# Input projection of a hybrid encoder layer: two units at a time as seven block products

## The chip, the cores and the metric

The kernel runs on one NeuronCore of a Trainium2 chip. The metric is the device time of one execution in microseconds (us), the median of several runs. Its engines work side by side, each on its own queue of instructions in program order: TensorE (PE in the profile; its weight loads are PEld), VectorE (DVE), ScalarE (ACT), GpSimd (POOL) and SyncE (SP), which only issues DMA transfers here. Semaphores order the work between them: an engine that comes to a wait stands still, and so does everything behind it on its queue.

## The reference

One layer of a streaming encoder on 1088 tokens (1024 of a new stream, 64 of a running one) plus 16 meta tokens in front of the new stream, 1104 in all. Model width 1024.

```python
hn = rmsnorm(h, norm_mix_w)
proj = hn @ w_in                      # 1024 x 3584
xt, b_gate, c_gate, q, k, v, g = jnp.split(proj, IN_SPLITS, axis=-1)   # seven parts of 512
ucat = jnp.concatenate([conv_hist.astype(h.dtype), c_gate * xt], axis=1)
conv_y = conv_w[0] * ucat[:, :T] + conv_w[1] * ucat[:, 1:T + 1] + conv_w[2] * ucat[:, 2:]
conv_out = b_gate * conv_y
qh = rotary(heads(q), pos)
kh = rotary(heads(k), pos) * (RET_HEAD_DIM ** -0.5)
o, new_state = retention_seq(qh, kh, vh, ret_state.astype(jnp.float32), lead)
...                                   # group norm of o, times silu(g)
h = h + jnp.concatenate([conv_out, ret_out], axis=-1) @ w_out
f = jnp.square(jax.nn.relu(rmsnorm(h, norm_ffn_w) @ w_up)) @ w_down
return h + f, new_hist, new_state.astype(h.dtype)
```

A final RMSNorm follows. The change touches the line `proj = hn @ w_in` for the six parts other than v, and how the operands of `@ w_out` are made.

## The kernel before

**Precision.** Every large product is made of three passes (`passes`, lines 1731 to 1735): an operand a is kept as a high part and the rest, a_hi and a_lo, and the product is a_hi b_hi + a_hi b_lo + a_lo b_hi. ACT makes the high part by a copy into the rounded type, DVE the low part by a subtraction.

**Stages.** (1) The x stage normalises and transposes nine tiles of 128 tokens into `hn_hi` and `hn_lo` (8 k-slices of 128 x 1104), with the v product (`v_part`) between the transposes on TensorE. (2) The projection, a loop over four heads: each head has six units (k, q, g, xt, c, b), each a column block of 128 of w_in. A unit is made in two halves of four k-slices; in each half the 1104 tokens (1088 or 1090 for some units) go in three groups of 368 columns, each group with its own PSUM bank. The retention of the head (steps kC, kA, UC, UA, sC, sA, oC, oA, kB, tC, UB, tA, sB, oB, tB) is put between these groups on TensorE by the table `AFTER`; each step writes PSUM bank 6 or 7 in turn, and ACT or DVE takes it. (3) `w_out`, in which the eight k-slices in the order `KORDER` go first over three token tiles (the trio), then over one tile at a time. (4) the FFN, sixteen groups; its up products are already made as seven block products (Strassen's scheme in Winograd's form) over 768 tokens, with 320 tokens done directly, and its down products too. The operands of the up products are sums of token blocks made by POOL (`pair_parts`) in three pieces, stored to DRAM (`xt_parts`) and loaded again (`load_xt`).

**Order in the projection.** SP loads a half of a unit's weights (`load_in`, line 511) into one of two slots when the split of the half before is done. ACT scales it with the norm weight and makes the high part at once (`split_in`, line 671), DVE the low part (line 1130). DVE takes k and q with a rotation (`rotary`, four operations a group, lines 1175 to 1179), multiplies c into u, runs the convolution (`conv`) and multiplies b; ACT takes g (with Silu) and xt. When a part of the mixed rows (conv_out or ret_out) is ready, ACT copies its high part into `mid_hi` and DVE its low part into `mid_lo` (`mix_lo`, line 1210), so that all but the last ones are split long before w_out. The semaphores are `w_split` (weights ready), `proj_done` (a group done by TensorE), `proj_dve` and `proj_act` (a group taken).

Of the kernel before, what the change touches and what calls it, by code (L numbers as in the profile page):

```python
# [66 lines left out]

UNITS = [("k", 3 * DC + DC, CGX), ("q", 3 * DC, CGQ), ("g", 3 * DC + 3 * DC, CGQ),
         ("xt", 0, CGC), ("c", 2 * DC, CGC), ("b", DC, CGQ)]
V_OFF = 3 * DC + 2 * DC  # L70
NU = len(UNITS)
HALVES = 2 * NU
# [7 lines left out]
ACT_UNITS = ["g", "xt"]  # L80
DVE_UNITS = ["k", "q", "c", "b"]
MIX_PARTS = ["tC", "tA", "tB", 0, 1, 2]
KORDER = [4, 5, 6, 7, 0, 1, 2, 3]
# [79 lines left out]
def build(nc, x_prompt, x_sample, state_conv, state_ret, meta_tokens, norm_mix_w, w_in, conv_w, ret_gn_w,  # L163
# [3 lines left out]
    with ctx:  # L167
# [12 lines left out]
        xt_dram = nc.dram_tensor("xt_parts", [4, P, 4, SB], F32, kind="Internal").ap()  # L180

        r1 = region(36864 + 28672 + 2 * SLOTS * 2048)
        hn_hi = sb("hn_hi", [P, KT, TH], r1, F32R)
        hn_lo = sb("hn_lo", [P, KT, TH], r1 + KT * TH * 4, F32R)
        wo_hi = sb("wo_hi", [P, KT, D], r1, F32R)
        wo_lo = sb("wo_lo", [P, KT, D], r1 + KT * TH * 4, F32R)
# [17 lines left out]
        ws_hi = sb("ws_hi", [P, 2, 4, P], r_fh + 5 * 2048, F32R)  # L204
        ws_lo = sb("ws_lo", [P, 2, 4, P], r_fh + 7 * 2048, F32R)
        raw = sb("raw", [P, 4, 512], r_fl + 5 * 2048)
        assert r1 + 2 * KT * TH * 4 <= r_fh + 5 * 2048
# [7 lines left out]
        r_norm = r_fl  # L215
        norm_row = sb("norm_row", [KT, P], r_norm)
        kd = sb("kd", [P, 4, HD], r_norm)
        kdC = sb("kdC", [P, 2, HD], r_norm + 2048)
        s_in = sb("s_in", [P, HD], r_norm + 3072)
        s_new = sb("s_new", [P, HD], r_norm + 3584)  # L220
        r2 = region(KT * (TP + TY) * 4)
        v_all = sb("v_all", [P, HEADS, TILES, HD], r2)
        xr = sb("xr", [P, 4, D], r2 + HEADS * TP * 4)
        wv_hi = sb("wv_hi", [P, KT, 512], r2 + KT * TP * 4, F32R)
        wv_lo = sb("wv_lo", [P, KT, 512], r2 + KT * TP * 4 + KT * 2048, F32R)
        wv_raw = sb("wv_raw", [P, KT, 512], r2 + KT * TP * 4 + KT * 2048)
# [3 lines left out]
        place["at"] = r_fl + 4096  # L230
        sm = sb("sm", [P, 4, P], region(2048))
        on = sb("on", [P, 4, HD], region(2048))
        rot = sb("rot", [P, BLK], region(BLK * 4))
        hc = sb("hc", [P, NCONST], region(NCONST * 4))
        assert place["at"] <= r_fl + 5 * 2048

# [22 lines left out]
        y = sb("y", [P, TY], region(TY * 4))  # L259
# [4 lines left out]
        vg = sb("vg", [P, TY], region(TY * 4))  # L264
# [42 lines left out]
        w_hi = sem("w_hi")  # L307
        w_split = sem("w_split")
        w_used = sem("w_used")
        proj_done = sem("proj_done")  # L310
        proj_act = sem("proj_act")
        proj_dve = sem("proj_dve")
# [69 lines left out]
        NX = 12  # L382
# [38 lines left out]
        H_OUT = HALVES * HEADS  # L421
        def raw_slot(n):

            m = n - H_OUT
            s = (m + 2) % 4
            return s, m // 4 + (H_OUT // 2 if s < 2 else 0)
# [73 lines left out]
        def _(sp):  # L500
# [52 lines left out]
            with sp.Fori(1, HEADS) as i:  # L553
                iteration(i, False)
# [1612 lines left out]
```

## Time and profile before

| | us |
|---|---|
| median of 3 runs | 1194.86 (1194.04 to 1195.35) |
| the profiled execution | 1194.73 |
| its span, first to last instruction | 1193.0 |

| engine | busy us | share of the span | instructions |
|---|---|---|---|
| PE | 1182.7 | 99% | 6491 |
| PEld | 1086.1 | 91% | 6491 |
| DVE | 874.5 | 73% | 1682 |
| ACT | 527.3 | 44% | 1192 |
| POOL | 291.1 | 24% | 222 |

The profile is one execution. Busy time is time in which an engine works on an instruction; matmuls overlap one another (a matmul of 368 columns is shown with 0.33 us and the next one starts 0.17 us after it), so a stretch of TensorE is timed by the starts of its matmuls and not by their durations. The granted clock is the share of full speed at which the matmul array ran. In a row of the timeline the first number is the start and the second the time from the first start to the last end of the merged instructions (x4 is four in a row).

### The profile page before, as it was taken

The numbers are of one execution on the slowest core, as the hardware profiler recorded it, in microseconds if no ns is written. First come the engines' busy times: TensorE is split into PE (matmuls) and PEld (weight loads), VectorE is DVE, ScalarE is ACT, GpSimd is POOL, SyncE is SP. The second block draws the span as 40 slices with busy tenths as digits, with TensorE's granted clock in tenths as the row PEclk, the third lists the DMA queues.
The fourth block names the chain that finished last, engine by engine and source line by source line (L and its number), as shares of the span: only waits on it lengthen the run. The fifth ranks groups of instructions, "written<-read, shape, count | busy, mean of one in ns | idle before, by whom it ended". The sixth has DMA issues, their size and how long they took to land.

```text
span 1193.0 us, 20709 instructions
## 1 busy us (share of the span) xinstructions
PE 1182.7 (99%) x6491; PEld 1086.1 (91%) x6491; DVE 874.5 (73%) x1682; ACT 527.3 (44%) x1192; POOL 291.1 (24%) x222
## 2 busy tenths in 40 slices
PE   9999999999999999999999999999999999999998
PEld 6899999999999888889889889989988988998996
DVE  5336665665665555389988898898898889889877
ACT  6424324333333332365345345435534534543556
POOL 0000000000000025443534333343353433334313
PEclk9999999999999999999999999999999999999999
DMA  7011111111111632240210121021021012112104
GB/s 267 25 28 45 39 40 46 42 46 29 48 37 55 203 116 71 76 154 18 71 62 26 53 62 47 32 70 53 18 70 61 24 56 62 45 35 70 62 27 151
DMA packets 92287, 75.82 MB, mean 64 GB/s; under 512 B 9672, under 2 KB 75728, under 8 KB 92256
## 3 DMA queue, kind: packets, MB, share of 16 engines
q1 hardware_dynamic: 92112, 75.18, 20.3%
q8 instruction: 16, 0.26, 0.1%
q10 hardware_dynamic: 144, 0.26, 0.1%
q14 instruction: 15, 0.12, 0.0%
HBM read 67.29 MB, written 8.13 MB: 63 GB/s over the span
## 4 chain that ended last, share of the span: by engine, by line
PE 94%; issue 2%; DVE 1%; DMA 1%; POOL 1%; ACT 1%; SPq 0%; POOLq 0%; DVEq 0%; ACTq 0%
PE pp L1733 29%; PE pp L1735 29%; PE pp L1734 29%; PE pp L1739 2%; PE pp L1740 1%; PE pp L1930 1%; PE pp L1859 1%; PE pp L1870 1%; PE pp L1852 1%; PE pp L1869 1%; PE pp L1750 0%; DVE h L1454 0%; DMA wv_raw<-in_w_in 0%; DMA fo_flat<-in_w_up 0%; PE pp L1876 0%
## 5 line engine op out<-in xcount | busy, mean ns | idle before, releaser
L1454 DVE TENSOR_TENSOR h<-pp,h 128x512 f32<-128x512 f32 x420 | 267.8, 682 | 6.0 <-PE pp L1735 5.9
L1733 PE MATMUL pp<-hn_hi,ws_hi 128*128 128x368 f32 (+2 forms) x576 | 191.8, 333 | 0.0
L1735 PE MATMUL pp<-hn_hi,ws_lo 128*128 128x368 f32 (+2 forms) x576 | 188.9, 328 | 0.0
L1734 PE MATMUL pp<-hn_lo,ws_hi 128*128 128x368 f32 (+2 forms) x576 | 188.9, 328 | 0.0
L1733 PE MATMUL pp<-do_hi,fo_hi 128*128 128x512 f32 x452 | 177.1, 392 | 1.1 <-DVE fo_lo L1447 1.1
L1734 PE MATMUL pp<-do_lo,fo_hi 128*128 128x512 f32 x452 | 176.4, 390 | 0.0
L1735 PE MATMUL pp<-do_hi,fo_lo 128*128 128x512 f32 x452 | 176.3, 390 | 0.0
L1735 PE MATMUL pp<-mid_hi,fo_lo 128*128 128x384 f32 (+1 forms) x528 | 170.0, 322 | 0.0
L1733 PE MATMUL pp<-mid_hi,fo_hi 128*128 128x384 f32 (+1 forms) x528 | 170.0, 322 | 0.0
L1734 PE MATMUL pp<-mid_lo,fo_hi 128*128 128x384 f32 (+1 forms) x528 | 169.9, 322 | 0.0
L862 ACT ACTIVATE fo_hi<-fo_flat 128x512 fp32r<-128x512 f32 x124 | 75.7, 624 | 115.8 <-POOL fo_flat L1699 63.4
L1658 POOL TENSOR_TENSOR fo_hraw<-mid_hi,mid_lo 128x512 f32<-128x512 f32 x9 | 11.4, 1291 | 456.9 <-DVE mid_lo L1391 451.3
L1403 DVE TENSOR_TENSOR fo_lo<-fo_flat,fo_hi 128x512 fp32r<-128x512 f32 x124 | 109.8, 907 | 4.1 <-ACT fo_hi L862 3.5
L1733 PEld LDWEIGHTS pp<-hn_hi,ws_hi 128*128 128x128 f32 x576 | 108.2, 188 | 0.2
L1734 PEld LDWEIGHTS pp<-hn_lo,ws_hi 128*128 128x128 f32 x576 | 108.3, 188 | 0.0
L1735 PEld LDWEIGHTS pp<-hn_hi,ws_lo 128*128 128x128 f32 x576 | 108.1, 188 | 0.0
L1733 PEld LDWEIGHTS pp<-do_hi,fo_hi 128*128 128x128 f32 x452 | 84.8, 188 | 21.9 <-issue 2.7
L1735 PEld LDWEIGHTS pp<-do_hi,fo_lo 128*128 128x128 f32 x452 | 84.9, 188 | 18.1
L1734 PEld LDWEIGHTS pp<-do_lo,fo_hi 128*128 128x128 f32 x452 | 84.9, 188 | 16.9
L1733 PEld LDWEIGHTS pp<-mid_hi,fo_hi 128*128 128x128 f32 x528 | 99.1, 188 | 0.8
L1734 PEld LDWEIGHTS pp<-mid_lo,fo_hi 128*128 128x128 f32 x528 | 99.1, 188 | 0.6
L1735 PEld LDWEIGHTS pp<-mid_hi,fo_lo 128*128 128x128 f32 x528 | 99.1, 188 | 0.0
(243 smaller groups left out, 2206.7 us busy)
## 6 DMA issues: line engine op xcount, KB each, us to landing
fo_flat<-in_w_up SPq DMA_DIRECT2D x64, 256.0 KB, 2.8
do_raw<-in_w_down SPq DMA_DIRECT2D x49, 256.0 KB, 3.2
raw<-in_w_in SPq DMA_DIRECT2D x48, 256.0 KB, 2.9
xr<-in_x_prompt SPq DMA_DIRECT2D x8, 512.0 KB, 6.3
raw<-in_w_out SPq DMA_DIRECT2D x16, 256.0 KB, 3.1
do_hraw<-in_w_down SPq DMA_DIRECT2D x15, 256.0 KB, 2.5
xt_parts<-fo_hraw SPq DMA_DIRECT2D x9, 256.0 KB, 3.2
xt_raw<-xt_parts SPq DMA_DIRECT2D x3, 768.0 KB, 7.9
```

What stands on the lines that cost most here:

```text
L862: act.activation(fo_hi[:, at, :], fo_raw[:, at, :], ACT.Copy).then_inc(ww_hi, 1)
L1403: dve.tensor_tensor(fo_lo[:, at, :], fo_raw[:, at, :], fo_hi[:, at, :].bitcast(F32), ALU.subtract).then_inc(ww_ready, 1)
L1454: dve.tensor_tensor(h_part(p, q), bank_of(p, q)[:, :], h_part(p, q), ALU.add).then_inc(dve_add, 1)
L1733: pe.matmul(out, a_hi, b_hi, start=start, stop=False, skip_group_check=again)
L1734: pe.matmul(out, a_hi, b_lo, start=False, stop=False, skip_group_check=again)
L1735: return pe.matmul(out, a_lo, b_hi, start=False, stop=stop, skip_group_check=again)
L1739: pe.matmul(out, a_hi_lo, b_hi, start=start, stop=False)
L1740: return pe.matmul(out, a_hi_lo, b_lo, start=False, stop=stop)
L1852: last = pe.matmul(out[:, c * HD:(c + 1) * HD], kd[:, c, :], v(c0 + c), start=True, stop=True)
L1859: last = pe.matmul(out[:, c * P:(c + 1) * P], kT[:, at:at + P], qT[:, at:at + P], start=True, stop=True)
L1869: pe.matmul(out[:, c * HD:(c + 1) * HD], sm[:, c, :], v(c0 + c), start=True, stop=False)
L1870: last = pe.matmul(out[:, c * HD:(c + 1) * HD], qT[:, at:at + P], st[:, (c0 + c) % 5, :], start=False, stop=True)
```

## The change

The six units of a head are taken in three runs of two: k and q, g and xt, c and b. In a run, the weights of both units over both halves of the k dimension make a 2 x 2 block matrix (A11, A12 for the first unit, A21, A22 for the second), and the first 768 tokens a 2 x 2 block matrix of token blocks (B11, B12, B21, B22: two times 384 tokens, two halves of k). The product is made of seven block products P1 to P7 of 4 k-slices x 384 columns in place of eight, from the weight sums S1 to S4 and the token sums T1 to T4. The other 336, 322 or 320 tokens are made directly (D0, D1). The order on TensorE is D0, P1, P2, D1, P6, P5, P7, P3, P4.

- **Token sums**: POOL makes them from `hn_hi` and `hn_lo` in three pieces (`token_parts`) during the v stage, four stores to DRAM for each; SP loads T1 and then, when v is done, T2, weight part A22, T3 and T4. ACT and DVE split them.
- **Weights**: ACT scales a part in place (`w_scaled`) and then copies the high part (`w_high`); POOL makes the four sums (`weight_sums`); DVE makes eight low parts (`w_low`), most of them over the raw part, so that a part that a sum still needs waits for that sum.
- **PSUM**: C11, C22 and C12 are each a sum of two banks' contents: ACT copies P1, P6 and P5 out as taps, DVE adds (`block_sum`).
- **Takings**: the evictions of k, q, c and b stay on DVE, g and xt on ACT, now by block.
- **Mixed rows** stay unsplit in `mid` until the end; after the last head ACT and DVE split them one k-slice at a time (`mid_high`, `mid_low`) beside w_out's weights. `KORDER` is 0, 1, 2, 4, 5, 6, 7, 3.
- **The retention steps** stand in 14 places instead of 9, all in runs 1 and 2.
- A new memory map for all of it.

The core of the diff:

```diff
+BLOCKS = ["D0", "P1", "P2", "D1", "P6", "P5", "P7", "P3", "P4"]
+I_SUM = ["S3", "S1", "S2", "S4"]
+I_HI = ["A11", "A12", "A21", "S3", "A22", "S1", "S2", "S4"]
+I_LO = ["A11", "A12", "A21", "A22", "S2", "S1", "S3", "S4"]
...
-AFTER = {(1, 2): ["kC", "kA"], (1, 4): ["UC", "UA"], (2, 2): ["sC", "sA"], (2, 4): ["oC", "oA"],
-         (3, 2): ["kB", "tC"], (3, 4): ["UB", "tA"], (3, 5): ["sB"], (4, 1): ["oB"], (4, 5): ["tB"]}
+AFTER = {(1, "D0"): ["kC"], (1, "P1"): ["kA"], (1, "P2"): ["UC"], (1, "D1"): ["UA"], (1, "P6"): ["sC"], (1, "P5"): ["sA", "oC"],
+         (1, "P7"): ["oA"], (1, "P4"): ["kB"], (2, "D0"): ["tC"], (2, "P1"): ["UB"], (2, "P2"): ["tA"], (2, "D1"): ["sB"],
+         (2, "P6"): ["oB"], (2, "P3"): ["tB"]}
...
+            sp.wait_ge(hpart_out, 64 * PIECES)
...
+            load_tx("T1")
+            sp.wait_ge(v_done, XTILES)
+            load_tx("T2")
+            load_in(0, 0, "A22")
+            load_tx("T3")
+            load_tx("T4")
...
+            def run(i, r, last):
+                sp.wait_ge(in_sum, summed(i, r, "C11"))
...
+                    load_next(i, r, "A11")
...
+                sp.wait_ge(iw_sum, n_part(I_SUM, i, r, "S4"))
...
+                    load_next(i, r, "A12")
...
+                sp.wait_ge(blk_done, blk(i, r, "D1"))
...
+                    load_next(i, r, "A21")
...
+                    sp.wait_ge(blk_done, blk(i, r, "P4"))
+                    load_next(i, r, "A22")
```

ACT's queue in a run:

```diff
+                w_high(i, r, "S3")
+                if first and r == 0:
+                    tx_high("T1")
+                w_scaled(i, r, "A22")
+                w_high(i, r, "A22")
...
+                w_high(i, r, "S1")
+                if first and r == 0:
+                    tx_high("T2")
+                take_tap(i, r, "P1")
+                w_high(i, r, "S2")
+                steps("P1")
+                w_high(i, r, "S4")
...
+                if more:
+                    w_next(i, r, "A11")
+                    w_next(i, r, "A12")
...
+                take_tap(i, r, "P6")
+                if more:
+                    w_next(i, r, "A21")
...
+                if r == 2:
+                    steps("P6")
+                take_tap(i, r, "P5")
+                if r == 2:
+                    tap0(i, 0)
```

DVE's queue in a run, and after the last one:

```diff
+            def w_low(i, r, name):
+
+                dve.wait_ge(iw_hi, n_part(I_HI, i, r, name))
+                uses = {"A21": "S1", "A22": "S2", "S3": "S2", "S2": "S4"}
...
+                w_low(i, r, "A21")
+                if first and r == 0:
+                    tx_low("T1", 1)
+                if r != 1:
+                    evict(i, "kxc"[r], "D0")
+                steps("D0")
+                if first and r == 0:
+                    tx_low("T2", 2)
+                w_low(i, r, "A22")
+                steps("P1")
+                block_sum(i, r, "C11")
+                w_low(i, r, "S2")
+                if r != 1:
+                    evict(i, "kxc"[r], "C11")
+                steps("P2")
+                w_low(i, r, "S1")
+                if r == 0:
+                    evict(i, "q", "D1")
+                steps("D1")
+                w_low(i, r, "S3")
+                w_low(i, r, "S4")
+                if first and r == 0:
+                    tx_low("T3", 3)
+                if more:
+                    w_low_next(i, r, "A11")
...
+                block_sum(i, r, "C22")
...
+                if r == 2:
+                    evict(i, "c", "C12")
+                    steps("P3")
+                    if last:
+                        conv(i, 0)
+                    evict(i, "b", "C21")
+                    conv(i, 1)
+                    evict(i, "b", "C22")
+                    conv(i, 2)
+                    evict(i, "b", "D1")
...
+            mid_low(1)
+            for n in range(1, KT):
+                split_out(2 * n)
+                split_out(2 * n + 1)
+                if n >= 2:
+                    mid_low(n)
```

What TensorE waits for before a block, beyond the weight parts:

```diff
+                elif name == "P6":
+                    pe.wait_ge(in_tap, tapped(i, r, "P1"))
+                    pe.wait_ge(tx_ready, 2)
+                elif name == "P7":
+                    pe.wait_ge(in_tap, tapped(i, r, "P6"))
+                    pe.wait_ge(tx_ready, 3)
+                elif name == "P3":
+                    pe.wait_ge(in_tap, tapped(i, r, "P5"))
+                elif name == "P4":
+                    pe.wait_ge(in_sum, summed(i, r, "C22"))
+                    pe.wait_ge(tx_ready, 4)
...
+                pe.wait_ge(wo_ready, 2 * i + 2)
+                pe.wait_ge(mix_ready, i + 1)
```

## Rows read from the trace of the kernel before

**Rows 1.** Waits of TensorE: who for whom, us in total, times, longest.

```profile
PE pp L1757 <- DVE on L1144: 2.3, 1, 2.3
PE pp L1733 <- DVE fo_lo L1447: 1.1, 3, 0.5
```

**Rows 2.** Stretches of the projection: length, busy us by engine, clock; first head and sum.

```profile
core 0: us, PE busy (x) PEld busy (x) DVE busy (x) ACT busy (x) POOL busy (x), PEclk, DMA share, GB/s
66.09:148.00 81.91, 81.91 (x525) 81.81 (x524) 47.15 (x146) 28.11 (x71) 0.00 (x0) 1.00 0.13 36
...
sum 327.63, PE 327.63 PEld 327.26 DVE 198.69 ACT 116.85 POOL 0.00; mean PE 81.91 PEld 81.81 DVE 49.67 ACT 29.21 POOL 0.00
```

**Rows 3.** Timeline of TensorE: start, length; matmuls of 368, 512, 320 and 384.

```profile
114.80 0.33 PE L1733 MATMUL pp<-hn_hi,ws_hi 128*128 128x368 f32 x1
...
115.80 0.33 PE L1733 MATMUL pp<-hn_hi,ws_hi 128*128 128x368 f32 x1
...
409.62 0.39 PE L1734 MATMUL pp<-wo_lo,mid_hi 128*128 128x512 f32 x1
...
410.98 0.39 PE L1734 MATMUL pp<-wo_lo,mid_hi 128*128 128x512 f32 x1
...
543.54 0.30 PE L1733 MATMUL pp<-mid_hi,fo_hi 128*128 128x320 f32 x1
...
547.05 0.34 PE L1733 MATMUL pp<-mid_hi,fo_hi 128*128 128x384 f32 x1
...
549.14 0.33 PE L1733 MATMUL pp<-mid_hi,fo_hi 128*128 128x384 f32 x1
```

**Rows 4.** Timeline of DVE in the x stage, the low parts of tile 3.

```profile
22.59 1.29 DVE L1156 TENSOR_TENSOR hn_lo<-pp,hn_hi 128x512 fp32r<-128x512 f32 x2 [1.64 <-ACT hn_hi L689]
```

**Rows 5.** Timeline of POOL, two pieces of the FFN's token sums.

```profile
441.25 3.79 POOL L1658 TENSOR_TENSOR fo_hraw<-mid_hi,mid_lo 128x512 f32<-128x512 f32 x3 [438.85 <-DVE mid_lo L1391]
445.00 2.27 POOL L1658 TENSOR_TENSOR fo_flat<-mid_hi,mid_lo 128x512 f32<-128x512 f32 x1
...
452.12 1.29 POOL L1666 TENSOR_TENSOR fo_flat<-fo_flat,fo_hraw 128x512 f32<-128x512 f32 x1
458.97 3.78 POOL L1658 TENSOR_TENSOR fo_hraw<-mid_hi,mid_lo 128x512 f32<-128x512 f32 x3 [5.55 <-DMA xt_parts<-fo_flat]
...
469.20 1.30 POOL L1666 TENSOR_TENSOR fo_flat<-fo_flat,fo_hraw 128x512 f32<-128x512 f32 x1
```

**Rows 6.** DMA issues: KB each, us from issue to landing (median, or least, median, most).

```profile
raw<-in_w_in SPq DMA_DIRECT2D x48, 256.0 KB, 2.9
...
mid_lo_raw<-xt_parts SPq DMA_DIRECT2D x1, 768.0 KB, 6.3
...
DMA to landing us min/median/max: 6.5/7.9/9.2
```

**Rows 7.** Timeline of ACT and DVE: the split of two 768 KB token parts.

```profile
512.09 2.85 ACT L946 ACTIVATE xt_hi<-xt_raw 128x1536 fp32r<-128x1536 f32 x2
...
515.17 3.42 DVE L1473 TENSOR_TENSOR xt_lo<-xt_raw,xt_hi 128x1536 fp32r<-128x1536 f32 x2
```

**Rows 8.** Scaling, high and low parts, one rotary and a POOL sum.

```profile
160.32 1.28 ACT L671 ACTIVATE ws_hi<-raw,norm_col 128x128 fp32r<-128x128 f32 x4 [4.73 <-PE pp L1735]
...
L798 ACT ACTIVATE wo_hi<-raw 128x512 fp32r<-128x512 f32 x16 | 9.8, 628 | 6.8 <-DMA raw<-in_w_out 6.5
...
L1316 DVE TENSOR_TENSOR wo_lo<-raw,wo_hi 128x512 fp32r<-128x512 f32 x16 | 10.8, 690 | 5.6 <-ACT wo_hi L798 5.4
...
156.68 0.54 DVE L1175 TENSOR_TENSOR kT<-pp,cos_t 128x368 f32<-128x368 f32 x1
...
158.81 0.53 DVE L1175 TENSOR_TENSOR kT<-pp,cos_t 128x368 f32<-128x368 f32 x1
...
532.88 1.30 POOL L1695 TENSOR_TENSOR fo_flat<-fo_flat 128x512 f32<-128x512 f32 x1 [6.42 <-PE pp L1735]
```

**Rows 9.** Timeline of DVE and ACT: normalisation of oB, first and last part, table load.

```profile
210.01 0.89 DVE L1280 BATCH_NORM_STATS2 bn<-pp 128x6 f32<-128x128 f32 x4 [3.40 <-PE pp L1870]
...
212.73 1.37 DVE L1299 TENSOR_SCALAR on<-pp,gs,small 128x128 f32<-128x128 f32 x4
...
205.45 1.28 ACT L772 ACT_TABLE_LOAD   x1
```

**Rows 10.** Timeline of DVE beside POOL's add at 445.00.

```profile
446.04 3.47 DVE L1403 TENSOR_TENSOR fo_lo<-fo_flat,fo_hi 128x512 fp32r<-128x512 f32 x2
```

More of the change, by code:

```diff
@@ L544, in _ @@
             load_x(3)
-            load_in(0, 0)
-            load_in(0, 1)
+            for name in ("A11", "A12", "A21"):
+                load_in(0, 0, name)
             for t in range(4, XTILES):
@@ L565, in _, with iteration @@
+            def iteration(i, last):
+                head_loads(i)
+                for r in range(RUNS):
+                    run(i, r, last and r + 1 == RUNS)
+            with sp.Fori(0, HEADS - 1) as i:
+                iteration(i, False)
+            iteration(HEADS - 1, True)
+            for m in range(4, 2 * KT):
+                sp.wait_ge(wo_ready, m - 3)
                 load_out(m)
-            sp.wait_ge(mix_ready, len(MIX_PARTS) * HEADS)
+            sp.wait_ge(ev_dve, NX + NX * HEADS)
@@ L1235, in take_unit @@
[L1235 to L1249 removed]
+                    dve.tensor_tensor(vm(i, col, n), bank[:, 0:n], vm(i, col, n), ALU.mult).then_inc(ev_dve, 1)
@@ L1340, in _, with iteration @@
+            def iteration(i, first, last):
+                for r in range(RUNS):
+                    run(i, r, first, last)
+            LINKS = 36
             start = chain["n"]
-            with dve.Fori(0, HEADS - 1) as i:
-                chain["base"] = i * LINKS
-                iteration(i, False)
+            iteration(0, True, False)
             assert chain["n"] == start + LINKS, chain["n"] - start
+            with dve.Fori(1, HEADS - 1) as i:
+                chain["base"] = (i - 1) * LINKS
+                iteration(i, False, False)
@@ new lines, in direct @@
+            def direct(i, r, name):
+                un = 2 * r + (name == "D1")
+                out = ps[IN_BANK[name]][:, 0:width(un)]
+                for kk in range(KT):
+                    part = f"A{un % 2 + 1}{kk // 4 + 1}"
+                    if kk % 4 == 0:
+                        pe.wait_ge(iw_ready, n_part(I_LO, i, r, part))
+                    k = kk % 4 * P
+                    last = passes(out, i_hi[part][:, k:k + P], i_lo[part][:, k:k + P], hn_hi[:, kk, DIRECT:DIRECT + width(un)],
+                                  hn_lo[:, kk, DIRECT:DIRECT + width(un)], start=kk == 0, stop=kk == KT - 1)
+                last.then_inc(blk_done, 1)
@@ new lines, in product @@
+            def product(i, r, name):
+                part, tokens = UP_OPERANDS[name]
+                pe.wait_ge(iw_ready, n_part(I_LO, i, r, part))
+                if name == "P1":
+                    pe.wait_ge(v_taken, XTILES)
+                elif name == "P6":
[9 more added lines that the diff above has]
+                    pe.wait_ge(tx_ready, 4)
+                out = ps[IN_BANK[name]][:, 0:SB]
+                for k in range(4):
+                    last = passes(out, i_hi[part][:, k * P:(k + 1) * P], i_lo[part][:, k * P:(k + 1) * P],
+                                  tx_part(tokens, False)[:, k, :], tx_part(tokens, True)[:, k, :],
+                                  start=k == 0 and name in IN_OPENS, stop=k == 3, again=name not in IN_OPENS)
+                last.then_inc(blk_done, 1)
```

733 lines of the change are left out of this document (450 added, 283 removed).

## The prediction

> **What bounds the kernel now.** I read the waits first. TensorE waited for another engine for about 4 us in the whole execution; the longest single wait after its first matmul is 0.5 us [rows 1]. So a saving in TensorE's instructions counts in full, and every new wait of TensorE counts in full too. Then I read the stage windows: the projection is the stretch from 66.09 to 393.72, 327.63 us, four heads of 81.91 us each, with TensorE busy in all of it, DVE busy for 49.67 us of a head, ACT for 29.21 and POOL for nothing [rows 2]. DVE and ACT have room, but the room says nothing about when their results come. The question is therefore which chain (DMA, ACT, POOL, DVE) ends later than TensorE wants it.
>
> **What is removed.** Per pair of units and for 768 tokens, 8 block products become 7. Column count per head and pass: before 6548 x 8 k-slices; after, the direct tokens cost 1940 x 8 and the products 3 x 7 x 4 x 384. With three passes and four heads that is 628,608 against 573,312 columns, 55,296 fewer, in 144 fewer matmuls. Price of a column: 24 matmuls of 320 take 547.05 - 543.54 = 3.51 us, 0.1463 us each, and 12 of 384 take 549.14 - 547.05 = 2.09 us, 0.1742 us each, so 0.436 ns a column and 6.8 ns a matmul besides; 368 columns take 1.00 / 6 = 0.167 us, which fits [rows 3]. Gain: 55,296 x 0.436 ns + 144 x 6.8 ns = 24.1 + 1.0 = 25.1 us. The retention steps stand in 14 places instead of 9; at about 0.08 us a place (an estimate, between nothing and one matmul of 0.17 us) 20 more places give back 1.6 us, 0 to 3. **Term 1: -23.5 us** (-25 to -21), a head of 76.0 us without waits.
>
> **The start.** TensorE reaches D0 of the first head at 66.1, needs A21 after D0, P1 and P2 (3.7 + 2.1 + 2.1 us) at 73.9, and A22 at 75.7 [rows 2, 3]. A22 is loaded by SP behind the wait for all token pieces and behind the loads of T1 and T2. The pieces: the first may start when tile 3 of hn_lo is ready, at 23.9 [rows 4]. The same eight POOL operations take 453.4 - 441.25 = 12.2 us and then 470.5 - 459.0 = 11.5 us, and POOL then waits 5.55 us for the stores [rows 5]. Three pieces with their stores: 23.9 + 12.2 + 5.6 + 11.5 + 5.6 + 11.4 + 5.6, about 75.5. A 768 KB piece lands in 6.3 us alone, and the next ones about 1.9 us apart (6.5, 7.9 and 9.2 us after issues 0.45 us apart) [rows 6]. T1 lands at 81.7, T2 at 83, A22 at 84, T3 at 85.5, T4 at 87.
> ACT then: T1 (1.47 us) 83.2; A22 scaled (1.28) 85.2, high part (0.63) 85.9; POOL's S1 86.5; S1 high 87.1; T2 88.6; tap of P1 89.1; S2 and S4 high 90.4; T3 91.9 [rows 7, 8]. DVE's queue begins with A21 low, and that waits for S1 because it overwrites its raw operand; behind it are T1, k.D0, T2 and A22 low, which the products need. A21 low 87.1, T1 low (1.75) 88.9, k.D0 (2.0, a rotary of 368 is 2.13) 90.9, T2 92.6, A22 low (0.69) 93.3 [rows 7, 8]. So D1 ends at 95.1. DVE goes on without rest through C11, S2, k.C11, S1, q.D1, S3, S4 and T3 to 102.1; P7 can start only then. ACT meanwhile takes the next A11, A12, the tap of P6, A21, T4 and the tap of P5 to 105.0; P3 waits for that, and P4 ends at 109.3. Without waits it is 87.9. **Term 2: +21.4 us**, and 0.3 us where the three first weight parts on ACT (three times 1.9 us in place of 2.4) delay the taking of v. The bounds: A22 at the place where its data lands and T2 at once behind it would give 15 us; slower stores and POOL against DVE 24 us.
>
> **The steady run k, q.** One chain: P4 of the run before ends; A22 loaded (0.3 + 2.9) and scaled 4.6; S1 on POOL (1.3) 6.0; A21 low 6.7; k.D0 8.7; A22 low 9.3; C11 (0.6) 9.9; only now SP may load the next A11: 12.9; ACT scales and takes A11 and A12, 1.95 us each, 16.8; tap of P6 17.3, behind both of them on ACT. TensorE would start P7 at 15.6 and starts at 17.4; P3 waits for the tap of P5 behind A21, 0.4 more [rows 3, 6, 8]. 2.25 us a head; in head 0 it lies within term 2. **Term 3: 3 x 2.3 = +6.9 us.** Between 0 (DVE rest of the previous head in time, DMA at its quickest) and 3.5 a head (below).
>
> **The run g, xt** has the retention steps between its blocks (some 5 us of TensorE more), which cover the same chain: next to nothing. **The run c, b:** the root for oB stands on ACT behind the tap of P6 and the next A21, with a table load of 1.28 us; oB's normalisation (0.89 + 1.37 + 1.8 of small operations) then ends 5.7 us after oB, then the first conv part (1.2) and C22, for which P4 waits [rows 9]. By my dates P3 begins 0.3 and P4 0.6 us late. **Term 4: +3.0 us** for heads 0 to 2 (0 to 6).
>
> **The end.** The split of mixed rows, formerly spread over the heads, stands at the end. Counted from the end of P4, DVE has c.C12, tB, a conv part, b.C21, two more conv parts, b.C22, b.D1, then mid_low(1) (about 1.3 us for 1024) and split_out(2) and (3), 0.69 each; these end at +9.1. TensorE's first k-slice is 18 matmuls of 0.227 us, 4.1 us [rows 3, 8]. It waits **+5.1 us** (term 5, 3 to 7) before the second; after that DVE needs 2.7 us a slice against 4.1 and stays ahead.
>
> **The sum**, against the profiled execution's 1194.73 us: -23.5 + 21.7 + 6.9 + 3.0 + 5.1 = +13.2, so 1207.9 us; the median of the runs shown is 0.13 us higher: 1208.0 us. Later stages keep their work and only shift: w_out and h loads are issued well before their use.
>
> **What is hidden.** DVE's work per head rises from 49.7 to about 60 us, under 76. w_in loads are as many as before; 3 MB of token parts move through DRAM once, beside the v stage. SP's head loads wait for b.D1, 4.7 us into the next head, with the next A11 load behind them, which is not due until 9.9. The new POOL sums: 12 x 4 x 1.3 us, in no one's way unless the two engines disturb each other.
>
> **Rivals.**
> (a) Faster. The start is shorter: if the stores take 3.2 us instead of 5.6, and POOL 1.27 us an operation, the loads start near 68, the start costs 13 us; and the chains of terms 3 and 4 fit into TensorE's time. Then -23.5 + 13.5 + 0 + 0 + 5 = -5, 1190. The point from which it is faster: terms 2 to 5 together under 23.5 us. For it speaks that each chain of terms 3 and 4 is late by less than a tenth of its length; against it, that POOL's 5.55 us is a measured wait and that DVE's order is fixed.
> (b) No change or little: only terms 3 and 4 are absent: +3.3, 1198.
> (c) POOL and DVE disturb each other. Two fo_lo operations (two SBUF operands) took 3.47 us instead of 1.38 beside POOL's add, which took 2.27 instead of 1.3 [rows 5, 10]. In each run A21 low, A22 low and S2 low lie beside POOL's sums: 0.6 us each on the chain of term 3, in head 0 on term 2 too. 3 x 1.5 + 2 + 2 = +8, 1216.
> The Trainium skill (GPSIMD Engine Reference, Specifications) says that POOL shares its SBUF interface with VectorE and that instructions with two SBUF inputs contend; by that rule the sums with a PSUM operand stay as they are.
> (d) The matmul clock. It is 1.00 in every stretch of the trace of before [rows 2], but TensorE never stands still there. After standing near 13 us at D1, it could resume at the lower of its two levels, 1.2 GHz instead of 2.4. D1's second half, P6 and P5 (1.8 + 2.1 + 2.1 us) would double; P7 waits for T3 until 102.1 anyway, so of 6.0 us at most 3.1 show: 1211.
> The Trainium skill (TensorE: Matmul & The Clock Gate, Part 1) says that an idle array falls to half rate and comes back only after sustained work; no run here shows it yet.
>
> **Chances.** The forecast with its neighbours (1200 to 1213) 0.50; (c) and (d), above 1213 or near it, 0.16; between 1197.3 and 1200, 0.05; (b) within the bound 0.12; (a) 0.17. I leave a tenth out on each side: 1190 to 1219. What a measurement can tell here is about 0.2%, 2.4 us: faster 0.17, same 0.12, slower 0.71.
>
> **What would show it.** In the profile after: TensorE idle near 74 to 93 for tile A21 and A22 low parts, then short idles before P7 and P3; blocks of 12 matmuls in 2.09 us; per head about 79 us; in heads 1 to 3 an idle of 2 us before P7 of the first pair, released by ACT; an idle of 5 us one k-slice into the w_out stage, released by DVE's wo_lo. The prediction is wrong if the loads of T1 start before 70 us, if C11 of the steady run is done before 8 us after its start, or if the end shows no idle.

## The result: slower by 1.65%

The changed kernel takes **1214.16 us** (median of 4 runs, 1213.27 to 1215.25) against 1194.45 us for the kernel before on the same chip (4 runs): ratio 1.0165, 95% interval 1.0147 to 1.0183. The forecast was 1208.0 us with 1190 to 1219 around it, so the sign and the range held and the centre was 6 us too low. The profiled execution has a span of 1213.5 us against 1193.0 before, 20.5 us more; all sums below are made on these two.

First the four heads, the windows of the changed kernel (columns as in [rows 2]):

```profile
66.39:166.74 100.35, 81.85 (x489) 79.43 (x488) 62.74 (x129) 50.62 (x109) 21.38 (x15) 0.90 0.24 77
166.74:248.74 82.00, 77.39 (x489) 75.35 (x489) 58.78 (x136) 44.72 (x106) 16.02 (x12) 1.00 0.15 42
...
330.62:409.04 78.42, 76.48 (x489) 75.35 (x489) 58.04 (x136) 42.42 (x94) 14.84 (x11) 1.00 0.18 54
sum 342.65, PE 313.10 PEld 305.39 DVE 238.13 ACT 182.56 POOL 68.26; mean PE 78.27 PEld 76.35 DVE 59.53 ACT 45.64 POOL 17.07
```

Each head took 81.91 us before, with TensorE busy throughout [rows 2]. Now TensorE is busy for 77.39 us of a middle head, but the two middle heads are no shorter, the last one is 3.5 us shorter and the first one 18.4 us longer. The stage as a whole is 15.0 us longer. Who holds TensorE up, in the table of its waits (who for whom; us in total, times, longest), where [rows 1] had 1.1 us after the first matmul:

```profile
PE pp L2057 <- DVE i_lo_A L1338: 17.8, 5, 12.6
PE pp L2057 <- ACT i_raw_S L882: 7.1, 7, 1.6
PE pp L2057 <- DVE wo_lo L1538: 3.9, 1, 3.9
PE pp L2057 <- DVE pp L1436: 3.3, 3, 1.2
```

The timeline of TensorE gives their places: start, length, instruction, and the idle time before it with its releaser. They are D1 of the first run (its two halves), P7 of the pair k, q and P3 and P4 of the pair c, b in the second head, and the second k-slice of w_out:

```profile
87.10 0.64 PE L2057 MATMUL pp<-hn_hi,i_hi_A 128*128 128x320 f32 x1 [12.61 <-DVE i_lo_A L1338]
...
94.11 0.64 PE L2057 MATMUL pp<-hn_hi,i_hi_A 128*128 128x320 f32 x1 [3.44 <-DVE i_lo_A L1338]
...
185.13 0.44 PE L2057 MATMUL pp<-tx_hi_T,i_hi_S 128*128 128x384 f32 x1 [1.62 <-ACT i_raw_S L882]
...
242.56 0.44 PE L2057 MATMUL pp<-hn_hi,i_hi_S 128*128 128x384 f32 x1 [0.91 <-ACT i_raw_S L882]
...
246.53 0.45 PE L2057 MATMUL pp<-tx_hi_T,i_hi_A 128*128 128x384 f32 x1 [1.19 <-DVE pp L1436]
...
417.20 0.50 PE L2057 MATMUL pp<-wo_hi,mid_hi 128*128 128x512 f32 x1 [3.88 <-DVE wo_lo L1538]
```

Two more views. Windows around the two long idles (columns as before, the last but two is the granted clock), and POOL beside DVE at the start of a pair:

```profile
66.39:74.49 8.10, 8.10 (x49) 7.76 (x47) 0.00 (x0) 1.23 (x2) 3.34 (x3) 1.00 0.48 132
...
86.00:100.00 14.00, 9.46 (x32) 9.06 (x33) 13.81 (x20) 6.46 (x12) 2.04 (x2) 0.50 0.21 57
...
102.00:109.78 7.78, 7.49 (x43) 7.07 (x42) 5.89 (x9) 4.05 (x8) 2.73 (x1) 1.00 0.00 0
...
417.20:424.00 6.80, 6.80 (x23) 5.46 (x24) 5.45 (x9) 3.97 (x6) 0.00 (x0) 0.75 0.66 224
```

```profile
171.52 1.30 POOL L1979 TENSOR_TENSOR i_raw_S<-i_raw_A,i_raw_A 128x512 f32<-128x512 f32 x1 [10.23 <-ACT i_raw_A L789]
172.77 1.30 POOL L1982 TENSOR_TENSOR i_raw_S<-i_raw_A,i_raw_S 128x512 f32<-128x512 f32 x1
174.22 1.56 POOL L1985 TENSOR_TENSOR i_raw_S<-i_raw_A,i_raw_S 128x512 f32<-128x512 f32 x1
...
172.85 1.77 DVE L1338 TENSOR_TENSOR i_lo_A<-i_raw_A,i_hi_A 128x512 fp32r<-128x512 f32 x1 [1.61 <-POOL i_raw_S L1979]
...
175.58 0.50 DVE L1396 TENSOR_TENSOR rot<-pp,sin_t 64x336 f32<-64x336 f32 x1
...
176.54 0.68 DVE L1338 TENSOR_TENSOR i_lo_A<-i_raw_A,i_hi_A 128x512 fp32r<-128x512 f32 x1
...
227.32 1.54 POOL L1985 TENSOR_TENSOR i_raw_S<-i_raw_A,i_raw_S 128x512 f32<-128x512 f32 x1
...
228.37 1.04 DVE L1338 TENSOR_TENSOR i_lo_A<-i_raw_A,i_hi_A 128x512 fp32r<-128x512 f32 x1
```

The low part of A21 takes 1.77 us where the same operation takes 0.68 five instructions later. The difference is not a general slowing: it started 0.08 us after POOL's sum of S2, which ran to 174.07, and ended at 174.62, 0.55 us behind that. The low part of A22 in the pair c, b (228.37) met the last 0.49 us of POOL's S4, which ran to 228.86, and ended at 229.41, again 0.55 us behind. So the delay is what was left of POOL's sum, not a share of it. The rotary operations, which read one operand from PSUM, keep their 0.50 us.

### The profile page after: what moved, and what is told of

Its sections match the earlier page's. It is cut to its first block, busy times and chain, and to the rows that moved or that the text cites. A ratio compares the mean times of both kernels' runs of the same rounds, so it can differ in the third digit from the quotient of the medians.

```text
span 1213.5 us, 21009 instructions
## 1 busy us (share of the span) xinstructions
PE 1169.8 (96%) x6347; PEld 1065.2 (88%) x6347; DVE 917.0 (76%) x1630; ACT 601.6 (50%) x1320; POOL 390.2 (32%) x294
## 4 chain that ended last, share of the span: by engine, by line
PE 73%; DVE 7%; DMA 5%; ACT 5%; issue 4%; POOL 4%; SPq 1%; DVEq 0%; ACTq 0%; POOLq 0%
PE pp L2057 23%; PE pp L2059 22%; PE pp L2058 22%; DMA i_raw_A<-in_w_in 4%; ACT i_raw_A L789 3%; PE pp L2063 2%; PE pp L2064 2%; DMA tx_parts<-kT 1%; POOL qT L1962 1%; POOL kT L1962 1%; DVE i_lo_A L1338 1%; POOL i_raw_S L1979 1%; PE pp L2270 1%; DVE on L1526 1%; DVE mid L1472 1%
## 5 line engine op out<-in xcount | busy, mean ns | idle before, releaser
L2057 PE MATMUL pp<-hn_hi,i_hi_A 128*128 128x320 f32 (+3 forms) x288 | 96.7, 336 | 17.8 <-DVE i_lo_A L1338 17.8
L1688 DVE TENSOR_TENSOR fo_lo<-fo_flat,fo_hi 128x512 fp32r<-128x512 f32 x124 | 100.0, 827 | 7.4 <-ACT fo_hi L1065 7.4
L789 ACT ACTIVATE i_raw_A<-i_raw_A,norm_col 128x128 f32<-128x128 f32 x192 | 61.2, 392 | 73.2 <-DMA i_raw_A<-in_w_in 73.1
L2058 PE MATMUL pp<-hn_lo,i_hi_A 128*128 128x320 f32 (+3 forms) x288 | 93.4, 324 | 0.0
L1732 DVE TENSOR_TENSOR fo_lo<-fo_flat,fo_hi 128x512 fp32r<-128x512 f32 x109 | 79.0, 726 | 18.6 <-PE pp L2059 15.6
L1715 DVE TENSOR_TENSOR do_lo<-do_raw,do_hi 128x512 fp32r<-128x512 f32 x109 | 80.9, 769 | 12.9 <-ACT do_hi L1087 6.6
L1338 DVE TENSOR_TENSOR i_lo_A<-i_raw_A,i_hi_A 128x512 fp32r<-128x512 f32 x24 | 33.4, 1403 | 56.4 <-POOL i_raw_S L1979 56.4
L2057 PEld LDWEIGHTS pp<-hn_hi,i_hi_A 128*128 128x128 f32 x288 | 55.4, 192 | 20.0 <-DVE i_lo_A L1338 19.8
```

Source lines behind the costliest of these rows:

```text
L789: last = act.activation(part, part, ACT.Copy, scale=norm_col[:, half + k:half + k + 1])
L1338: dve.tensor_tensor(i_lo[name][:, :], i_raw[name][:, :], i_hi[name][:, :].bitcast(F32), ALU.subtract).then_inc(iw_ready, 1)
L1688: dve.tensor_tensor(fo_lo[:, at, :], fo_raw[:, at, :], fo_hi[:, at, :].bitcast(F32), ALU.subtract).then_inc(ww_ready, 1)
L1715: dve.tensor_tensor(do_lo[:, i, :], do_raw[:, i, :], do_hi[:, i, :].bitcast(F32), ALU.subtract).then_inc(d_ready, 1)
L1732: dve.tensor_tensor(fo_lo[:, at, :], fo_raw[:, i, :], fo_hi[:, i, :].bitcast(F32), ALU.subtract).then_inc(f_ready, 1)
L2057: pe.matmul(out, a_hi, b_hi, start=start, stop=False, skip_group_check=again)
```

## The experiments

All times are medians; the changed kernel is 1214.16 us, the kernel before 1194.45 to 1195.28 in every comparison.

**1. Is the start a matter of when A22 is loaded?**

```diff
-            for name in ("A11", "A12", "A21"):
+            for name in I_RAW:
                 load_in(0, 0, name)
...
             load_tx("T2")
-            load_in(0, 0, "A22")
...
                 w_low(i, r, "A21")
                 if first and r == 0:
-                    tx_low("T1", 1)
+                    dve.wait_ge(hpart_out, 64 * PIECES)
...
                 w_low(i, r, "S4")
                 if first and r == 0:
+                    tx_low("T1", 1)
+                    tx_low("T2", 2)
                     tx_low("T3", 3)
```

DVE's new wait is there because k.D0 overwrites buffers from which the last piece is stored.

> A22 of the first run is loaded with the first three parts, ahead of the token pieces; the splits of T1, T2 and T3 stand behind the weight parts on ACT and on DVE. My theory (the start is a chain of loads, ACT and DVE, with A22 and T1 in its middle): POOL's S1 ends near 71, A21 low 72, k.D0 waits for the last store to 76.8, A22 low 77.5, D1 ends near 79.5, T1 is ready near 85, T3 low near 89, run 0 of head 0 ends at 96 to 98 instead of 109.8; in all 12 to 13 us less than the changed kernel: 1201.5. Rival (the lower matmul clock is what makes the start dear, and it comes back late whatever stands before): TensorE still stands still for 6 us, so D1, P6 and P5 run at the lower level, the end of run 0 is near 101, and 9 us are saved: 1205. Rival (the chain is set by the token pieces' loads alone, A22 is hidden behind T1): under 4 us saved, above 1210.

Measured: 1205.94 us, 8.2 less than the changed kernel (ratio to before 1.0093, 1.0076 to 1.0109); in the traces the projection alone is 10.7 us shorter. The 12.61 us before D1 and the 3.44 us inside it shrank to 0.43 and 1.06, but a new idle stood before P6, and run 0 ended at 101.05 instead of 109.78. DVE's timeline shows why:

```profile
84.73 1.75 DVE L1345 TENSOR_TENSOR hn_lo<-hn_raw,hn_hi 128x1536 fp32r<-128x1536 f32 x1
86.40 3.42 DVE L1345 TENSOR_TENSOR tx_lo_T<-tx_raw_T,tx_hi_T 128x1536 fp32r<-128x1536 f32 x2
```

I had put the low parts of T1 to T3 behind two rotaries and four weight parts, so T2 low, which P6 needs, came at 88.1 and TensorE waited 8.4 us for it. And behind that wait the clock counted: P6 took 3.97 us and P5 2.50 instead of 2.09 each, 2.3 us together, with nothing else late to hide it. The chain theory holds (data moved, and the idle with it), but its size does not; the clock rival had the end of run 0 (101) and the saving (9) nearly right.

**2. Are the short waits ACT's queue?**

```diff
                     w_next(i, r, "A11")
-                    w_next(i, r, "A12")
...
                 take_tap(i, r, "P6")
-                if more:
-                    w_next(i, r, "A21")
...
+                if more:
+                    w_next(i, r, "A12")
...
                 take_tap(i, r, "P5")
+                if more:
+                    w_next(i, r, "A21")
```

> On ACT the tap of P6 stands ahead of the next A12, and the tap of P5 ahead of the next A21, in every run. My theory (terms 3 and 4: TensorE waits for taps that stand in ACT's queue behind weight parts): the waits for the tap of P6 before P7 (1.6 us in heads 1 to 3) and for the tap of P5 before P3 (0.3 to 0.9 us), and the wait of DVE for the root of oB, go away; A12 and A21 are half a microsecond later, which no one notices. 3 x 1.7 + 3 x 2 + 1 = 8 to 12 us less than the changed kernel: 1202 to 1206. Rival (contention of POOL and DVE makes the chain late, and the tap is only what ended last): the waits pass to DVE's A22 low, S2 low or C22, and under 4 us are saved: 1210 to 1213.

Measured: 1208.28 us, 5.9 less (1.0110, 1.0093 to 1.0127). In the profiled executions the heads are 97.73, 79.86, 79.70 and 77.29 us, 8.1 less in all, but the stretch behind the projection, which the edit doesn't touch, is 1.5 us longer. No wait for a tap is left in TensorE's table; the wait before P4 of the pair c, b grew from 1.2 to 1.7 us, because DVE's first conv part, ahead of C22, waited for the conv tap that ACT now made behind A21. So the queue theory holds for what it named. Its size does not: 5.9 us is under the 8 to 12 expected and above the rival's 4. A part passed on to the next operation in the same queue.

**3. Is the idle at the end DVE's order?**
```diff
                     evict(i, "b", "C21")
+                    if last:
+                        mid_low(1)
+                        split_out(2)
+                        split_out(3)
                     conv(i, 1)
...
-            mid_low(1)
-            for n in range(1, KT):
+            for n in range(2, KT):
```

> In the last run of the last head, DVE takes the low part of slice 1 of mid and the splits 2 and 3 of w_out directly behind b.C21, ahead of two conv parts, b.C22 and b.D1. My theory (term 5 is DVE's queue): the splits end 4.5 us after P4 instead of 8.1, so the idle of 3.9 us one k-slice into w_out shrinks to 0.3; the matmuls behind it, which ran at a granted clock of 0.75 in the 6 us from 418 to 424, run at full rate; DVE is then late for slice 2 by about 1 us. 3.5 to 4 us less than the changed kernel: 1210.5. Rival (the clock falls for another reason, or the wait passes on whole to slice 2): at most 1.5 us less, 1212.7 or more.

Measured: 1214.34 us, no change (1.0164, 1.0147 to 1.0181). The idle before the second k-slice went, and DVE was late for the third:

```profile
418.04 0.47 PE L2059 MATMUL pp<-wo_hi,mid_hi 128*128 128x512 f32 x1 [1.89 <-DVE mid_lo L1545]
```

The clock fell behind it again, to a mean of 0.74 over 419 to 425: 1.2 GHz at first and 2.4 after. My expectation failed and the rival was right: two conv parts and two evictions moved behind two splits push the next two splits back. The work has to be spread between the slices.

**4. Did the fallen clock cost anything at the start?**

```diff
+                        if first and r == 0 and name == "D1":
+                            for n in range(66):
+                                pe.matmul(ps[6][:, 0:384], hn_hi[:, 0, 0:P], hn_hi[:, 0, 0:384], start=True, stop=True)
                         bank_free(i, r, name)
```

> Ahead of D1 of the first run TensorE multiplies tokens by tokens 66 times (384 columns, 0.174 us each at the full rate, 11.5 us in all) into a bank that nobody reads then; this fills the wait for A22, and nothing is left out of the kernel. Theory of the clock (the array runs at the lower level from about 80 to 100 only because it stood still): the granted clock stays at 1.00 through 74 to 100, D1's second half and P6 take half as long, P6 ends 2 to 3.5 us earlier, and with P7 held by T3 low until about 102 in any case, 2 to 4 us are saved: 1210 to 1212. Rival (the clock falls for the load or the power of the stretch, not for the rest): the granted clock is low there in this kernel too, and the time is the same within 1 us, or longer.

Measured: 1216.27 us (1.0176, 1.0159 to 1.0193), 2.1 more than the changed kernel with overlapping intervals. In the traces the projection is 0.5 us shorter and the untouched stretch behind it 2.9 us longer, so the difference isn't from the start. The windows:

```profile
74.00:88.00 14.00, 12.50 (x73) 12.21 (x72) 2.70 (x2) 6.21 (x10) 3.98 (x3) 1.00 0.71 254
88.00:100.00 12.00, 7.04 (x33) 6.79 (x32) 11.81 (x19) 4.31 (x10) 0.10 (x1) 0.72 0.23 65
```

With the matmuls in between the clock stayed at 1.00 to 88, so the fall there follows from the standing still. But D1 then ran its first half quickly and waited 4.96 us instead of 3.44 for A22 low, and P4 of run 0 ended at 109.92 instead of 109.78: DVE's queue sets that date at either clock. T3 low, for which P7 waits, was done at 102.65 against 102.72. I had allowed the clock up to 3.1 us there; in this kernel it cost nothing. Where no later result was due (experiment 1) the fall cost 2.3 us.

**5. What do POOL's sums cost?** Each sum is made on 8 columns and the other 504 are filled with zeros, so this kernel leaves the weight sums out and its output is not the layer's. One of the four:

```diff
-                pool.tensor_tensor(w["S1"], w["A21"], w["A22"], ALU.add).then_inc(iw_sum, 1)
+                pool.tensor_tensor(w["S1"][:, 0:8], w["A21"][:, 0:8], w["A22"][:, 0:8], ALU.add)
+                pool.memset(w["S1"][:, 8:512], 0.0).then_inc(iw_sum, 1)
```

> POOL's four weight sums of a run are made on 8 columns only and the other 504 are filled with zeros, which reads nothing; so the sums of the weights are left out, and all other work and all waits stay. Theory of contention (rival c: two-operand sums of POOL slow DVE's two-operand subtractions, 1.77 and 1.04 us for A21 and A22 low in one run instead of 0.69): DVE's low parts all take 0.69, and with POOL's pass shorter too (1.3 us to under 1 us each) the chain of every run gains 1 to 2.5 us, the waits before P7 and P3 go to 0, 8 to 12 us less than the changed kernel: 1202 to 1206. Theory of the queue (ACT's order holds the taps back whatever DVE does): A12 and A21 on ACT are set by loads that follow C11, so only the chain S1, A21 low, C11 is shorter, by 0.5 to 1 us, and 2 to 5 us are saved: 1209 to 1212.

Measured: 1201.80 us, 12.4 less (1.0058, 1.0042 to 1.0073), at the far end of what the contention theory gave. A sum with its fill now takes some 0.7 us, and DVE:

```profile
166.67 0.69 DVE L1338 TENSOR_TENSOR i_lo_A<-i_raw_A,i_hi_A 128x512 fp32r<-128x512 f32 x1 [0.89 <-POOL i_raw_S L1981]
```

The middle heads are 77.81 and 77.99 us, 4.2 and 3.9 less. The waits lie where a chain through POOL and DVE (S1, A21 low, k.D0, A22 low, C11, the next A11) meets a tap standing in ACT's queue behind that A11 and A12. So both edits work on the same waits: this one brings a middle head to 77.8 us with the queues as they were, and experiment 8 to 77.9 with the sums as they were, by the order of the queues alone. The two halves of this edit, shorter sums (0.6 us earlier) and no blocking (1.1 us), are not separated by it.

**6. Is the store between the pieces what makes the loads late?**
```diff
+                h_parts = [h_first, h_second][n % 2]
...
-                if n:
-                    pool.wait_ge(hpart_out, 64 * n)
+                if n == 2:
+                    pool.wait_ge(hpart_out[0], 64)
```

h_first is the old four buffers, h_second those of the four weight sums, each with its own counter of stores.

> The second of the three token pieces is made in the four buffers of the weight sums, free then, instead of in qT and kT, so POOL doesn't wait for a store between pieces (it waited 5.6 and 5.5 us). My theory (the loads of T1, T2 and A22 are as late as POOL and the stores make them, and the rest of the start follows them): the pieces end at 59.6 instead of 68.5, T1 is loaded at 66 instead of 74.8, and everything up to the end of run 0 is 8 to 9 us earlier: 1205.5. Rival (DVE's and ACT's queues set the end of run 0 by themselves): under 4 us saved, 1210 or more.

Measured: 1204.56 us, 9.6 less (1.0083, 1.0067 to 1.0098), 1 us more than expected. POOL went from the first piece to the second and third without a wait; T1 was loaded at 63.00 instead of 74.84 (DMA issue on SP), and run 0 ended at 99.75, 10.0 us earlier.

**7. All repairs together.** Experiments 1, 2 and 6; the first conv tap ahead of A21 on ACT and the first conv part behind c.C12 and tB on DVE; and the end spread:

```diff
+                    conv(i, 0)
+                    evict(i, "b", "C21")
                     if last:
-                        conv(i, 0)
-                    evict(i, "b", "C21")
+                        mid_low(1)
+                        split_out(2)
+                        split_out(3)
                     conv(i, 1)
+                    if last:
+                        split_out(4)
+                        split_out(5)
+                        mid_low(2)
                     evict(i, "b", "C22")
+                    if last:
+                        split_out(6)
+                        split_out(7)
+                        mid_low(3)
                     conv(i, 2)
```

> All repairs together: A22 loaded early with the token splits behind the weight parts; the second piece in its own buffers; the taps ahead of A12 and A21 on ACT, the first conv tap ahead of A21 too and DVE's first conv part behind C22 and C12; and at the end the low parts of slices 1 to 3 spread between the last conv parts. My theory (the waits of terms 2 to 5 are queue orders and one buffer, TensorE's own work is less by some 19 to 23 us): D1 of the first run starts without a long wait, run 0 ends at 88 to 92 instead of 109.8 (-18 to -21), the taps give 8 to 11, the end 3.5 to 5: 1178 to 1184, faster than the kernel before by about 1.1%. Rival (TensorE's gain is smaller than counted, or contention grows as the engines are packed): 1185 to 1193. It falls if it isn't under 1192.

Measured: 1187.09 us, ratio to before **0.9934** (0.9921 to 0.9948): faster than the kernel before, by 0.66% where I had expected 1.1%. The time lies in the rival's range, 1185 to 1193. What is missing is in the main one line of the table of waits:

```profile
PE pp L2069 <- DVE tx_lo_T L1350: 7.2, 1, 7.2
```

The stretch from the first w_out matmul to TensorE's last is 795.1 us against 793.8 before and 799.0 changed, so the spread order at the end did what moving it at one place had not (798.1 in experiment 3).

**8. That last wait.** The high parts on ACT are moved in the same way.

```diff
                 w_low(i, r, "S2")
+                if first and r == 0:
+                    tx_low("T1", 1)
+                    tx_low("T2", 2)
+                    w_low(i, r, "S1")
+                    w_low(i, r, "S3")
+                    tx_low("T3", 3)
+                    evict(i, "k", "C11")
                     evict(i, "q", "D1")
...
```

> The kernel with all repairs, in which TensorE still waited 7.2 us before P6 of the first run, now with the token splits as their data land: on ACT T1 behind S1, T2 behind S2, T3 behind S4; on DVE T1 and T2 behind S2 low, then S1, S3 and T3, and k.C11 and q.D1 behind these. My theory (that wait was DVE's queue, not the loads, which were there by 75): P6 starts near 80 instead of 86, P4 of run 0 ends near 90.5 instead of 98.2, and TensorE no longer stands still long enough for its clock to fall: 7 to 8 us less than with all repairs before, 1179 to 1181. Rival (the loads or ACT's high parts hold it): 2 to 4 us less, 1183 to 1185.

Measured: 1182.79 us, ratio **0.9900** (0.9883 to 0.9916), 4.3 less than in experiment 7 instead of 7 to 8. P6 began at 79.26, as expected, but P3 and P4 then waited for a weight part and for C22 from the same queue, 1.05 and 1.40 us. T4 low, ahead of C22, took 2.85 us instead of 1.75: it had started at 87.24 beside POOL's next sum, which ran to 88.47. The granted clock was 1.00 in all four heads. The heads:

```profile
66.37:147.55 81.18, 76.75 (x489) 75.42 (x488) 61.59 (x128) 50.77 (x109) 16.61 (x12) 1.00 0.23 70
147.55:225.47 77.92, 76.66 (x490) 75.42 (x490) 58.29 (x137) 44.73 (x106) 16.13 (x12) 1.00 0.16 44
...
sum 314.27, PE 306.42 PEld 301.70 DVE 238.07 ACT 182.99 POOL 63.82; mean PE 76.60 PEld 75.42 DVE 59.52 ACT 45.75 POOL 15.96
```

This is the measure of what the change saves in TensorE: 306.42 us busy against 327.63 [rows 2].

**9. Can the blocking be stepped round?** One more wait: POOL makes S2 only when A21 low is done.

```diff
                 pool.wait_ge(in_sum, summed(i, r - 1, "C12"))
+                pool.wait_ge(iw_ready, n_part(I_LO, i, r, "A21"))
```

> The changed kernel with one more wait: POOL makes S2 only after DVE has made the low part of A21, so POOL's work keeps its length and only the overlap goes. Theory of contention (it is the overlap that stretches A21 low from 0.69 to 1.77 us): A21 low takes 0.69 again in every run, k.D0, A22 low and C11 come 1 us earlier, the wait before P7 of the first pair falls from 1.6 to about 0.6 and those of the third run by 0.5 each: 3 to 6 us less than the changed kernel, 1208 to 1211. Rival (POOL's 1.3 us a sum is what counts, for S2 and S4 are then late by 0.7 us more, and S2 low or S4 low ends last): no change within 1.5 us, or slower.

Measured: 1212.96 us (1.0153, 1.0136 to 1.0170), 1.2 less: within the rival's bound. A21 low did take 0.69 us, but in the pair k, q POOL's S4 slid under A22 low, and that was held instead:

```profile
172.94 1.56 POOL L1986 TENSOR_TENSOR i_raw_S<-i_raw_A,i_raw_S 128x512 f32<-128x512 f32 x1
...
170.66 0.69 DVE L1338 TENSOR_TENSOR i_lo_A<-i_raw_A,i_hi_A 128x512 fp32r<-128x512 f32 x1 [1.62 <-POOL i_raw_S L1979]
...
173.27 1.78 DVE L1338 TENSOR_TENSOR i_lo_A<-i_raw_A,i_hi_A 128x512 fp32r<-128x512 f32 x1
```

S4 ended at 174.50 and A22 low at 175.05, again 0.55 us behind it. So this run doesn't show the overlap to be cheap; it shows that one wait only moves it, in this pair. The wait inside D1 is 0.71 us there instead of 0.57 and the one before P7 1.56 instead of 1.62.

**10.** The same wait in the kernel of experiment 8, with the diff of experiment 9.

> The two edits together: token splits as their data land, and POOL's S2 behind DVE's A21 low. If the overlap costs on the chain here too: the wait of 0.6 us inside D1 and that of 0.3 us before P7 go in heads 1 to 3, 2 to 3 us less than with the token splits alone. Otherwise the same within 1 us.

Measured: 1183.30 us (0.9906, 0.9890 to 0.9923), the same. The wait inside D1 grew from 0.6 to 1.1 to 1.5 us: the second of the two outcomes.

## Why the prediction was right, and where its sizes were off

Against the 76.6 us that TensorE needs for a head (experiment 8), the 20.5 us divide as follows:

| step | forecast | measured | from |
|---|---|---|---|
| 1 TensorE's work | -23.5 | -21.2 | 306.42 - 327.63 |
| 2 start, with the first head's share of 4 | +22.7 | +24.1 | 100.35 - 76.6, and 0.3 before |
| 3 and 4, heads 1 to 3 | +8.9 | +12.5 | 82.00, 81.88, 78.42 less 76.6 each |
| 5 end | +5.1 | +5.2 | 799.0 - 793.8 |
| sum | +13.2 | +20.5 | |

(The rows are rounded: they add to 20.6. The traces leave the last row uncertain, see term 5.)

**What bounds the kernel.** Right: TensorE stood still for next to nobody before, and every new wait counted in full. That DVE's and ACT's room says nothing about their dates decided the sign.

**Term 1**, mis-sized by 2.3 us, just inside its bounds. A block of 384 does take 2.09 to 2.12 us, but one behind a retention step or a wait takes 2.17 to 2.29; I had put 0.08 us on the added step places alone, and a middle head has 0.8 us more busy time than in experiment 8 (77.39 against 76.6), where the three longest of its five waits are gone. That the waits cause it is read from the rows, not tested.

**Term 2.** The chain came out nearly as dated. T1 was loaded at 74.84 (forecast 75.5), A22 scaled from 82.56 (84), A21 low done at 87.04 (87.1), A22 low at 94.05 (93.3), P4 at 109.78 (109.3). The three pieces with 5.61 and 5.50 us of waiting for stores are the pattern of [rows 5]. Experiments 1 and 6 show two of its links, A22 and the wait for the stores, by moving them. That the dates agree so well is in part luck, for errors cancelled: A22 was there 1.5 us sooner, while A21 low took 1.64 us instead of 0.69 beside POOL's S2, and T1 low 2.83 instead of 1.75 beside S4. Also, the wait forecast before P7 was taken up by the slower clock (rival (d)).

**Terms 3 and 4** are the step that failed in size: 2.25 + 1 us a head forecast, 5.4 measured in the middle heads. The releasers were those forecast (the tap of P6 behind A11 and A12 on ACT before P7; the tap of P5 and C22 in the pair c, b), and experiment 2 confirms the queue. In the second head the waits divide like this. The pair k, q has 0.57 inside D1 and 1.62 before P7, 2.2 together, which is term 3 as forecast, though by two shifts that cancel: C11 was done 11.0 us into the head instead of 9.9, and TensorE too was 1.2 us later at P7. The pair c, b has 0.33, 0.91 and 1.19, 2.4 together where term 4 had 1.0. The other 0.8 is the busy time under term 1.
Behind both pairs stands rival (c): POOL's sums stretched a low part by up to 1.08 us where I had priced 0.6 from the two operations of [rows 10]. That price was misread. The row of 3.47 us is two operations of 1.77, both held by a sum; the second of them alone is

```profile
447.74 1.77 DVE L1403 TENSOR_TENSOR fo_lo<-fo_flat,fo_hi 128x512 fp32r<-128x512 f32 x1
```

so the trace of before already had (3.47 - 1.38) / 2 = 1.05 us an operation. The rival's sum, 3 x 1.5 + 2 + 2, makes 8.5 and not 8, and its 1.5 a pair is less than the three operations it names at 0.6 each. In the third run of a head A21 low took 1.77 and A22 low 1.04, which pushed C11, the next A11 and with them the table load and the root for oB. Experiment 5 puts sums and blocking together at some 4 us a head, so forecast and rival were not alternatives: both mechanisms were there, and the first one's chain ran through the second one's place. How the 4 us divide between the length of the sums and the blocking is not shown.
The Trainium skill (SBUF — State Buffer, "SBUF: two separate sides") says that the port pair shared by the two engines is an exclusive lock held for the whole instruction, and that the other engine fully blocks. The trace agrees: the operation ended 0.55 us behind POOL's sum whether it had stood for 1.22 us (172.85) or 0.49 (228.37). In experiment 5 it ran its 0.69 us beside the fill with zeros, which reads nothing.

**The pair g, xt** was put at nothing, and has no wait longer than 0.5 us: right, though both low parts were held there too (1.76 and 1.78 us in the second head).

**Term 5**: near the right total by luck, with other parts. The idle was 3.88 us instead of 5.1, since mid_low(1) and the two splits ended 8.1 us behind P4 and not 9.1; the rest is the clock, which I had not put there: nine matmuls behind the idle, most of them at 1.2 GHz, took 3.70 us instead of 2.05 (417.20 to 420.90). This term is the least certain: in the six traces whose edits don't touch the stretch behind the projection (experiments 1, 2, 4, 5, 6 and 9) it took 799.6 to 801.9 us, against 799.0 in the changed kernel's own. So the end cost 5 to 8 us.

**Rival (d)** happened and cost nothing at the start (experiment 4): slowed, TensorE came to P7 at 102.90, and T3 low had been ready at 102.72. At full rate it would have stood there instead, the argument with which I had cut its price; the bound of 3.1 us was too high. The place where the clock did cost was the end, which I had left out.
The Trainium skill (TensorE: Matmul & The Clock Gate, Part 1) says that the array falls to half rate when idle and returns after sustained work. The trace agrees: 0.50 from 86 to 100, and back at 1.00 near the end of P6, with TensorE at work without a rest from 94.11. So P6 took 3.32 us, P5 its 2.11 at full rate, and D1's two halves 1.6 us more each; of the 6.0 us priced, 2.8 arose in D1's second half and P6, and the wait for T3 low would have filled them.

**Rivals (a) and (b).** The point named for (a), waits under 23.5 us together, is where experiments 7 and 8 lie: the change is worth 1.0% once its waits are mostly gone. As it stands, it gives back nearly twice what it saves.

## What to carry to other kernels

When one engine is full, price a saving in its work by counting, and then date every producer's result against it: the four chains here were each late by 1 to 13 us while no helper engine was busy for more than three quarters of a head. A queue order that was right for the old plan must be drawn up anew for the first pass, the steady pass and the last one; moving one item passes a part of the wait on (experiments 1 and 2) or all of it (3 and 9), spreading the items by their due dates removes most of it (7 and 8). Where POOL and DVE both read two SBUF operands, count the DVE operation as ending about 0.55 us (for 128 x 512) after POOL's.

## What the hardware showed that I hadn't expected

A DVE subtraction with two SBUF operands that starts during a POOL sum ends 0.55 us after it (174.62 behind 174.07, 229.41 behind 228.86, in experiment 9 175.05 behind 174.50), while DVE operations with a PSUM operand beside the same sums keep 0.50 us. Where it started in the last 0.1 us of the sum, it took its usual 0.68 us (557.90, beside a sum that ended at 557.96). POOL is held too: S4's sum, begun 0.4 us before DVE's operation ended, took 1.56 us instead of 1.30.
The granted clock fell to 1.2 GHz after an idle of 1.89 us in experiment 3 as well as after 3.88 in the changed kernel (means of 0.74 and 0.75 over the 6 to 7 us shown, which are a part at either level). After an idle of 1.88 us before D1 in experiment 6 it stayed at 1.00 (76.87 to 79.00), and so it did behind the idles of 1.6 us before P7. So the length of the idle alone does not decide it; what does, these runs don't show.
